# Two transformer blocks on one core: expert rows stacked high over low, and low weight parts written over the raw weights

**Profile.** One profiled execution on the slowest core, in us unless ns is written; L12 is line 12 of the kernel. 1 busy time (PEld: TensorE's weight loads), 2 busy tenths in 40 slices (PEclk: granted clock), 3 DMA queues, 4 the chain that ended last, 5 costly groups with the idle time before them and its releaser, 6 DMA issues.

```text
span 1680.8 us, 25723 instructions
## 1 busy us (share of the span) xinstructions
PE 1640.5 (98%) x10980; PEld 1284.0 (76%) x10980; DVE 890.2 (53%) x1174; ACT 723.8 (43%) x1084; POOL 32.4 (2%) x56
## 2 busy tenths in 40 slices
PE   8999999998999999998999999999999999999998
PEld 7878644434988644434989998899889899988997
DVE  7777422114677411113658656655566685675555
ACT  4775211112675311112655643544447464454443
POOL 0000000000000000000000000000000100000000
PEclk9999999999999999998999999999999999999999
DMA  9637999997746999997745564565556355546651
GB/s 277 215 132 270 376 416 416 417 383 253 252 155 244 380 416 418 417 401 273 227 151 164 182 203 155 203 198 185 180 166 200 117 185 180 197 163 213 200 177 75
DMA packets 193111, 413.11 MB, mean 246 GB/s; under 512 B 16416, under 2 KB 130848, under 8 KB 176608
## 3 DMA queue, kind: packets, MB, share of 16 engines
q1 hardware_dynamic: 191904, 409.81, 68.3%
q10 hardware_dynamic: 1088, 1.57, 0.4%
HBM read 409.52 MB, written 1.84 MB: 245 GB/s over the span
## 4 chain that ended last, share of the span: by engine, by line
PE 91%; DVE 4%; ACT 2%; DMA 1%; issue 1%; POOL 0%; SPq 0%; ACTq 0%; DVEq 0%
PE PS L1627 13%; PE PS L500 11%; PE PS L504 11%; PE PS L501 11%; PE PS L508 9%; PE PS L512 9%; PE PS L511 9%; PE PS L1649 7%; PE PS L527 2%; PE PS L1661 2%; PE PS L1602 2%; DMA weights_raw<-in_w_in 1%; DVE weights_lo L480 1%; DVE hT_lo L716 1%; DVE h L740 1%
## 5 line engine op out<-in xcount | busy, mean ns | idle before, releaser
L480 DVE TENSOR_TENSOR weights_lo<-weights_raw,weights_hi 128x1024 fp32r<-128x1024 f32 x368 | 431.3, 1216 | 184.9 <-ACT weights_hi L473 184.4
L473 ACT ACTIVATE weights_hi<-weights_raw 128x1024 fp32r<-128x1024 f32 x368 | 365.6, 1045 | 126.5 <-PE PS L512 67.2
L500 PE MATMUL PS<-hT_hi,weights_hi 128*128 128x256 f32 (+1 forms) x1456 | 411.2, 282 | 0.9 <-ACT bias L883 0.9
L504 PE MATMUL PS<-hT_hi,weights_lo 128*128 128x256 f32 (+1 forms) x1456 | 409.5, 281 | 2.2 <-DVE weights_lo L480 2.2
L501 PE MATMUL PS<-hT_lo,weights_hi 128*128 128x256 f32 (+1 forms) x1456 | 408.7, 281 | 0.0
L500 PEld LDWEIGHTS PS<-hT_hi,weights_hi 128*128 128x128 f32 (+1 forms) x1456 | 274.5, 189 | 4.8 <-issue 2.5
L504 PEld LDWEIGHTS PS<-hT_hi,weights_lo 128*128 128x128 f32 (+1 forms) x1456 | 274.4, 188 | 3.2 <-DVE weights_lo L480 3.0
L501 PEld LDWEIGHTS PS<-hT_lo,weights_hi 128*128 128x128 f32 (+1 forms) x1456 | 274.5, 189 | 1.2
L508 PE MATMUL PS<-weights_hi,opa_hi 128*128 128x512 f32 x384 | 153.1, 399 | 0.2
L512 PE MATMUL PS<-weights_hi,opa_lo 128*128 128x512 f32 x384 | 152.2, 396 | 0.0
L511 PE MATMUL PS<-weights_lo,opa_hi 128*128 128x512 f32 x384 | 151.0, 393 | 0.0
(11 more groups left out here) (333 smaller groups left out, 2375.4 us busy)
## 6 DMA issues: line engine op xcount, KB each, us to landing
weights_raw<-in_w_in SPq DMA_DIRECT2D x80, 1024.0 KB, 5.7
weights_raw<-in_w_ff SPq DMA_DIRECT2D x64, 1024.0 KB, 5.3
arena<-in_w_down SPq DMA_DIRECT2D x24, 1024.0 KB, 14.1
arena<-in_w_up SPq DMA_DIRECT2D x20, 1024.0 KB, 10.8
arena<-in_w_gate SPq DMA_DIRECT2D x14, 1024.0 KB, 12.5
weights_at_hi<-in_w_down SPq DMA_DIRECT2D x14, 1024.0 KB, 12.7
weights_at_lo<-in_w_gate SPq DMA_DIRECT2D x14, 1024.0 KB, 14.3
weights_raw<-in_w_up SPq DMA_DIRECT2D x12, 1024.0 KB, 15.9
```

The lines of the kernel that those rows point to most:

```text
L473: act.activation(u.flat[0][:, c:e], u.x[:, c:e], ACT.Copy).then_inc(*sig.mark("w_hi", u.u, i))
L480: dve.tensor_tensor(u.flat[1][:, c:e], u.x[:, c:e], u.flat[0][:, c:e].bitcast(F32), ALU.subtract).then_inc(*sig.mark("w_lo", u.u, i))
L500: pe.matmul(o, w[0], x[0], start=start, stop=False)
L504: return pe.matmul(o, w[1], x[0], start=False, stop=stop)
```

**Starting point.**

| | before |
|---|---|
| median of the runs | 1682.72 us |
| the profiled execution's own time | 1682.05 us |
| its span | 1680.8 us |
| TensorE busy | 1640.5 us (98%) |
| VectorE busy | 890.2 us (53%) |
| ScalarE busy | 723.8 us (43%) |
| share of TensorE in the chain that ended last | 91% |
| low rows of an expert on VectorE (L1888), 32 times | 751 ns each, 24.0 us |
| HBM read | 409.52 MB |

**Reference program.**

```python
def grouped_moe(h, router_w, router_b, w_gate, w_up, w_down):
    ...
    gate = jnp.sum(jax.nn.one_hot(idx, N_EXPERTS, dtype=jnp.float32) * wts[..., None], axis=-2)
    out = jnp.zeros_like(h)
    for e in range(N_EXPERTS):          # 16 experts, two per token
        hid = jax.nn.silu(h @ w_gate[e]) * (h @ w_up[e])
        out = out + gate[..., e:e + 1] * (hid @ w_down[e])
    return out

def first_block(...):                   # h: 256 x 1024
    for i in range(DEPTH):
        u = h @ w_in[i]
        ...
        h = layer_norm(DEEPNORM_ALPHA * h + mix, ln1_g[i], ln1_b[i])
        ffn = grouped_moe(h, router_w, router_b, w_gate[i], w_up[i], w_down[i])
        ple = jax.nn.sigmoid(h @ ple_gate[i]) * (p[i] @ ple_proj[i])
        h = layer_norm(DEEPNORM_ALPHA * h + ffn + ple, ln2_g[i], ln2_b[i])
```

**Modification.** Rows of an expert: one tile of 128 x 1024 in place of two of 128 x 512, high parts in partitions 0 to 63 and low parts in 64 to 127; the one-hot product takes all 128 rows at once. ScalarE and VectorE make the rows in two halves of 512 columns. The gates of a group are picked with two experts' columns at a time. Dense units: the low part is written over the raw unit; there are five raw places, three high ones and no low ones, and a raw place is free when the unit has been used. The experts' own places are three, four experts' units in place of three come after the first w_o unit, a layer's last ten units may lie in raw places, and two loads of norm parameters stand one unit later.

```diff
-N_FIRST, N_EARLY, N_LATE = 3, 3, 4
+N_FIRST, N_EARLY, N_LATE = 4, 3, 4
...
-        NRAW, NSPLIT = 3, 3
+        NRAW, NSPLIT, NOWN = 5, 3, 3
         raw = sb("weights_raw", [P, NRAW, UNIT])
+        low_in_place = unrounded("weights_low", [P, NRAW, UNIT], dt=F32R)
         w_hi = sb("weights_hi", [P, NSPLIT, UNIT], F32R)
         whole_hi = unrounded("weights_at_hi", [P, NSPLIT, UNIT])
-        w_lo = sb("weights_lo", [P, NSPLIT, UNIT], F32R)
-        whole_lo = unrounded("weights_at_lo", [P, NSPLIT, UNIT])
...
-        y_e = (sb("expert_rows_hi", [P, 2, 512], F32R), sb("expert_rows_lo", [P, 2, 512], F32R))
+        y_e = sb("expert_rows", [P, 2, D], F32R)
-        unit_own = sb("units_of_experts", [P, 2, UNIT])
+        unit_own = sb("units_of_experts", [P, NOWN, UNIT])
...
-                    held[at], free_from[at] = u, u - 2.2
-                    for i in split:
-                        held[i], free_from[i] = u, u
+                    for i in (at, NRAW + d):
+                        held[i], free_from[i] = u, used[name]
...
-                           (left > 10 or i >= NRAW and i not in (NRAW + d, NRAW + NSPLIT + d)) and
+                           (left > 10 or i != NRAW + d) and
...
-                    self.flat = w_hi[:, d, 0:size], w_lo[:, d, 0:size]
+                    self.flat = w_hi[:, d, 0:size], low_in_place[:, self.raw, 0:size]
...
         def load_unit(sp, u):
             if u.former is not None:
-                former = units[u.former]
-                sp.wait_ge(*(sig.at("ps", former.name) if former.expert or u.raw >= NRAW else sig.at("w_lo", u.former, 1)))
+                sp.wait_ge(*sig.at("ps", units[u.former].name))
...
-                for j in range(GROUP):
-                    for c in range(2):
-                        for t in range(NT):
-                            e_ = GROUP * group + j
-                            last = pe.matmul(PS[SLOTS * c:SLOTS * c + SLOTS, b, j:j + 1], to_slot[:, t, j, :].bitcast(F32),
-                                             gate[:, t, e_:e_ + 1], start=t == 0, stop=t == 1)
+                e0 = GROUP * group
+                for j in range(GROUP - 1):
+                    for t in range(NT):
+                        pe.matmul(PS[:, b, 2 * j:2 * j + 2], to_slot[:, t, j:j + 2, :].rearrange("p e s -> p (e s)").bitcast(F32),
+                                  gate[:, t, e0 + j:e0 + j + 2], start=t == 0, stop=t == 1)
+                for c, j in ((0, GROUP - 1), (1, 0)):
+                    for t in range(NT):
+                        last = pe.matmul(PS[SLOTS * c:SLOTS * c + SLOTS, b, 6 + c:7 + c], to_slot[:, t, j, :].bitcast(F32),
+                                         gate[:, t, e0 + j:e0 + j + 1], start=t == 0, stop=t == 1)
...
             def add_to_tokens(e_):
                 pe.wait_ge(*sig.at("dve_took", n_(f"rows {e_ - e_ % 2}")))
-                for part in range(2):
-                    pe.wait_ge(*(sig.at("dve_took", n_(f"down {e_}")) if part else sig.at("moe_act", n_(f"down {e_}"))))
+                for half in range(2):
+                    pe.wait_ge(*sig.at("dve_took", n_(f"down {e_} rows {half}")))
                     for t in range(NT):
-                        for half in range(2):
-                            r = slice(SLOTS * half, SLOTS * half + SLOTS)
-                            last = pe.matmul(PS[:, 4 + 2 * t + half, :], from_slot[r, e_ % 2, t * P:(t + 1) * P],
-                                             y_e[part][r, e_ % 2, :], start=e_ == 0 and part == 0,
-                                             stop=e_ == N_EXP - 1 and part == 1)
+                        last = pe.matmul(PS[:, 4 + 2 * t + half, :], from_slot[:, e_ % 2, t * P:(t + 1) * P],
+                                         y_e[:, e_ % 2, 512 * half:512 * half + 512], start=e_ == 0, stop=e_ == N_EXP - 1)
...
-                act.activation(y_e[0][:, e_ % 2, :], PS[:, banks.of(name), :], ACT.Copy,
-                               scale=gate_of(e_ // GROUP)[:, e_ % GROUP:e_ % GROUP + 1]).then_inc(*sig.mark("moe_act", name))
+                for half in range(2):
+                    r = slice(SLOTS * half, SLOTS * half + SLOTS)
+                    act.activation(y_e[0:SLOTS, e_ % 2, 512 * half:512 * half + 512], PS[r, banks.of(name), :], ACT.Copy,
+                                   scale=gate_of(e_, half)).then_inc(
+                        *sig.mark("moe_act", name + f" rows {half}"))
...
-                dve.wait_ge(*sig.at("moe_act", name))
-                dve.scalar_tensor_tensor(y_e[1][:, e_ % 2, :], PS[:, banks.of(name), :],
-                                         gate_of(e_ // GROUP)[:, e_ % GROUP:e_ % GROUP + 1], y_e[0][:, e_ % 2, :].bitcast(F32),
-                                         ALU.mult, ALU.subtract).then_inc(*sig.mark("dve_took", name))
+                for half in range(2):
+                    r, c = slice(SLOTS * half, SLOTS * half + SLOTS), slice(512 * half, 512 * half + 512)
+                    dve.wait_ge(*sig.at("moe_act", name + f" rows {half}"))
+                    dve.scalar_tensor_tensor(y_e[SLOTS:P, e_ % 2, c], PS[r, banks.of(name), :],
+                                             gate_of(e_, half), y_e[0:SLOTS, e_ % 2, c].bitcast(F32), ALU.mult,
+                                             ALU.subtract).then_inc(
+                        *sig.mark("dve_took", n_(f"down {e_} rows {half}")))
...
-            if (name, l) in (("mla 0", 1), ("gla v0", 0)):
+            if (name, l) in (("diff q0", 1), ("gla v1", 0)):
```

More of the change, by code:

```diff
@@ L284, in sb, with unrounded @@
             return ctx.enter_context(nc.sbuf_tensor(name, shape, dt))
-        def unrounded(name, shape, behind=0):
+        def unrounded(name, shape, behind=0, dt=F32):
             size = 4 * int(np.prod(shape[1:]))
-            return nc.alloc_sbuf_tensor_at(name, shape, F32, offset=nc.sbuf_base - behind - size)
+            return nc.alloc_sbuf_tensor_at(name, shape, dt, offset=nc.sbuf_base - behind - size)
         sig = Signals(lambda name: ctx.enter_context(nc.semaphore(name)))
@@ L360, in of_expert @@
             return name.startswith(("gate ", "up ", "down "))
-        N_PLACE = NRAW + 2 * NSPLIT + 9
-        AT_OWN = range(N_PLACE - 9, N_PLACE - 7)
+        N_PLACE = NRAW + NSPLIT + NOWN + 7
+        AT_OWN = range(NRAW + NSPLIT, N_PLACE - 7)
         AT_A, AT_LOW, AT_HIGH, AT_PARAMS, AT_PLE, AT_GAINED, AT_ROWS = range(N_PLACE - 7, N_PLACE)
@@ L369, in place_of @@
                 return raw[:, i, :]
-            if i < NRAW + 2 * NSPLIT:
-                return (whole_hi, whole_lo)[(i - NRAW) // NSPLIT][:, (i - NRAW) % NSPLIT, :]
+            if i < NRAW + NSPLIT:
+                return whole_hi[:, i - NRAW, :]
             if i in AT_OWN:
@@ L377, in assign_places @@
         def assign_places():
+            order = []
+            for name, *_ in plan:
+                if not of_expert(name):
+                    order.append(name)
+                    if name.startswith("ple gate 3"):
+                        order += [n for n, *_ in expert_units(a, int(name[-1]))]
+            used = {name: i for i, name in enumerate(order)}
             held, free_from, found, dense, left = [None] * N_PLACE, [-10.0] * N_PLACE, [], 0, 0
@@ L384, in assign_places @@
                     d = dense % NSPLIT
-                    split = NRAW + d, NRAW + NSPLIT + d
-                    found.append((at, held[at], d, tuple(held[i] for i in split)))
-                    held[at], free_from[at] = u, u - 2.2
-                    for i in split:
-                        held[i], free_from[i] = u, u
+                    found.append((at, held[at], d, held[NRAW + d]))
+                    for i in (at, NRAW + d):
+                        held[i], free_from[i] = u, used[name]
                     dense += 1
@@ L392, in assign_places @@
                 if left == 0:
-                    left, v = 6 * N_EXP, place[f"ple gate 3 {name[-1]}"] + 1
+                    left, v = 6 * N_EXP, used[f"ple gate 3 {name[-1]}"] + 1
                     for i, at in ((AT_A, -1), (AT_LOW, -1), (AT_HIGH, -1), (AT_PARAMS, -0.5), (AT_GAINED, -0.4),
@@ L404, in assign_places @@
                 found.append((at, held[at], None, None))
-                held[at], free_from[at] = u, v + 6 * N_EXP - left
+                held[at], free_from[at] = u, used[name]
                 left -= 1
@@ L469, in split_scalar @@
             act.wait_ge(*sig.at(f"raw{u.raw}_loaded", u.u))
-            if u.former_split[0] is not None:
-                act.wait_ge(*sig.at("ps", units[u.former_split[0]].name))
+            if u.former_split is not None:
+                act.wait_ge(*sig.at("ps", units[u.former_split].name))
             for i, (c, e) in enumerate(u.halves):
@@ L475, in split_vector @@
         def split_vector(dve, u):
-            if u.former_split[1] is not None and units[u.former_split[1]].expert:
-                dve.wait_ge(*sig.at("ps", units[u.former_split[1]].name))
```

(33 more changed lines are left out.)

**Estimate beforehand.** TensorE was taken to bound the kernel, with DMA also full. Adds -8.6 us, pick 0 to -2 and tails +1.2 gave about -8 us, 1 to 2 us expected back in waits: 1676 us, range 1668 to 1686.

**Effect.** Run time stayed within half a per cent, up by 0.19%.

The changed kernel takes 1684.97 us (median of 12 runs, 1682.32 to 1686.67) against 1681.92 us for the kernel before on the same chip (12 runs, 1679.8 to 1683.32). The ratio is 1.0019 with a 95% interval of 1.0012 to 1.0027: a loss of 0.19%, about 3 us, small but clear of the measurement. The profiled execution took 1685.7 us, its span is 1684.5 us.

A forecast was written before the change was run, and what follows sets the result against it.

The forecast's parts named there:

- the price of the pick: Gate pick per expert group: ten products instead of sixteen, six twice as wide, cost about the same; 0 to -2 us.
- The adds: add_to_tokens in each of 32 experts: four products of 128 rows replace eight of 64, saving 0.27 us each, 8.6 us.
- 0.22 us per product: Price of a 512-column product on TensorE, taken as 3.49 us / 16, so an add's four take about 0.87 us.
- the tail: After a layer's last expert: a second VectorE half of about 0.75 us, less two saved products, adds 0.6 us per layer.
- the dense stretches: Dense units: five raw places freed at use replace three freed at the split; same reach, nothing gained or lost.
- The rival that the prediction named as the strongest: Expert loads queue behind waiting dense loads; TensorE waits 2.6 us per unit, about 1695 us with four per layer; slower: 0.18.

**Why the prediction was wrong.**

The prediction gave 1676 us and a gain; the change made the kernel 0.19% slower, 1684.97 against 1681.92 us. The main cause is the wide gate pick, the small products that fetch the gates of four experts: with only that pick put back to sixteen narrow products, the kernel took 1678.55 us beside 1682.3 us for the kernel before, and the loss of 0.19% became a gain of 0.24%.

The step that failed was the price of the pick. The prediction said that ten products in place of sixteen, six of them with weights twice as wide, should cost about the same, 0 to -2 us. They cost 1.56 us per group of four experts instead of 1.04 us, 0.52 us more, 4.2 us over eight groups. The products move one or two columns each, so their count says little: the loads of weights set the time. In the trace a load of 128 columns lasts 192 ns and the next one starts 112 ns after it; loads of 64 columns last 137 ns and start 29 ns apart on average, because those for the two halves of the output partitions run side by side. That the small ones are cheap in this order only was shown by turning the order alone: with all products of one half of the output partitions before those of the other, the same 32 instructions took about 1.75 us instead of 1.05 us. The Trainium skill, in "TensorE: Matmul & The Clock Gate", section "LDWEIGHTS (loading the stationary operand)", says that a load's time goes by its columns, P / 1.2 ns, which gives an estimate of 107 ns for 128 columns; here they start 112 ns apart. In "TensorEngine Tiling (Array Packing)", section "Key Properties", the Trainium skill says that different tiles can load weights and multiply in parallel; the 1.05 against 1.75 us agree. The profile before held the warning: its 32 loads last 137 ns each and fit into 1.04 us, which they can only if they run side by side.

The pick also cost clock, which the prediction did not have at all. Behind the first pick of a layer, a stretch in which TensorE loads weights and moves hardly any columns, the granted clock fell from 2.4 to 1.2 GHz, and the following 48 instructions took 12.2 instead of 10.5 us. In the traces this came in one of the two layers of the changed kernel, in both layers of the kernel with the rows part alone, and in one layer of the kernel with the slow order of narrow products; in none of the eight layers of the four kernels whose pick took about 1.05 us. That a longer pick brings it is thus borne out by seven traces; why it came in one layer and not in the other is open.

The adds gained, but less than the sum had and not where it had it. The sum had eight products of 64 rows in 1.14 us becoming four of 128 rows in 0.87 us: 0.27 us per add, 8.6 us for 32 adds. The four took 1.10 us, so halving the number saved 0.03 to 0.04 us: the eight had run two by two, for the two halves of the input rows. The prediction's 0.22 us per product was read from down products that run two by two as well (they start at 272.357 and 272.384, then at 272.816 and 272.843 us). Yet the period of an iteration fell by 0.21 us. The other 0.17 us came ahead of the add: from the last transpose to its first product it took 0.20 us before and 0.03 us after. Before, the products change there from 128 rows to 64, and after they do not; that this is the reason was not tested. The sign of this step was thus right in part by luck. The 14 adds in a layer's loop gave 2.95 us, 5.9 us for both layers.

The other two adds of a layer are in the tail, and there the step failed in size: the prediction had 0.6 us more per layer, from one more VectorE half of 0.75 us after the last expert, less two saved products (by its own 0.22 us per product this would be 0.31 us). It was 1.55 us (11.45 to 13.00 us from the down product of expert 14 to the norm). Two adds wait, not one, since in the last iteration no gate and up products stand between the down product of expert 14 and its add; each waits for VectorE's low half, 0.75 us, where it used to start on ScalarE's high part alone; and the adds saved nothing there, 1.43 and 1.22 us on the chain both before and after. With the low rows left out of these adds the waits ahead of them fell from 5.4 to 2.3 us in all.

That the dense stretches would be as before held: with the weights part alone the ratio is 0.9995 (0.9985 to 1.0004). The rival that the prediction named as the strongest, TensorE starved of weights because raw places are held until use, did not come: TensorE has no wait for a load in the expert stage, though the DMA engines moved 399 GB/s there.

In sum, per layer: adds in the loop -2.95 us, pick +2.1 us, tail +1.55 us, and 1.7 us where the clock fell; with one such fall +3.1 us for both layers, in two traces whose spans differ by 3.7 us. That this comes so near the 3.05 us between the medians is partly luck, since runs of the changed kernel lie up to 4.4 us apart.

**What to carry to other kernels.**

Count a tiny product by its weight load and by what it can run beside, not by how many there are: merging pairs of half-width products into full-width ones removes instructions and can take longer. Before pricing such a merge, look in the profile whether the pairs start together: then they already share the time that the merged product will take. When two operands are stacked so that one product takes both, the product waits for the later of them; look at the places where no other work fills that wait, which are the last iterations. When one change has a gain and a loss of a few microseconds each, a ledger of starts on the chain of waits finds both, where the whole time shows only their difference.

**What the runs showed of the hardware that was not expected.**

Sixteen float32 products of 64 weight columns and one moving column took 1.05 us when the halves of the output partitions alternate after every second product, and about 1.75 us half by half, with the same instructions. Eight products of 64 rows and 512 columns, two by two on the two halves of the input rows, took 1.14 us, and four of 128 rows 1.10 us; from a transpose over 128 rows to the first product it was 0.20 us when that had 64 rows and 0.03 us when it had 128. Passes of ScalarE and VectorE over 64 partitions took 684 and 750 ns, against 687 and 751 ns over 128. A stretch at 1.2 GHz came behind the first gate pick of a layer in four of the six layers whose pick took 1.56 or 1.75 us and in none of the eight with 1.05 us; it cost 1.7 us.
